# Layer 0's second norm: two down steps and the turning tile by tile, the first key block projected as token rows

## The chip, the cores and the metric

The kernel runs on one core of a Trainium2 chip. Its time is the device time of one execution, in microseconds (us); several executions are made and their median is given. The core's engines run side by side and are tied by semaphores only: TensorE (PE in rows; PEld is its weight load), VectorE (DVE), ScalarE (ACT), GpSimd (POOL) and SyncE (SP), which issues the loads. SBUF is the on-chip memory, PSUM the eight banks of 128 x 512 float32 words that TensorE writes.

## The reference

Two layers over x of 256 tokens x 1024, float32. Layer 0: an attention and an SSD mixer in parallel, a norm, a dense SwiGLU, a second norm. Layer 1: a dilated attention over 16 heads, a norm, a mixture of experts, a norm. The change is where layer 0 ends and layer 1 begins:

```python
def swiglu(x, w_in, w_down):
    g, u = jnp.split(x @ w_in, 2, axis=-1)
    return (jax.nn.silu(g) * u) @ w_down          # w_down: 2816 x 1024
...
        x = layer_norm(DEEPNORM_ALPHA * x + f, ln_ffn_g[l], ln_ffn_b[l])
...
def odd_mixer(x, w_qkv, w_out, rel_bias):
    q, k, v = jnp.split(x @ w_qkv, 3, axis=-1)    # w_qkv: 1024 x 3072
```

## The kernel before

The 256 tokens are two tiles of 128 (t = 0, 1) and each tile is worked in two halves of 512 columns. Every float32 operand of a large product is split into a high part and the rest (hi and lo), and one product is three matmuls, hi x hi, hi x lo, lo x hi (`mm3`).

Weights come in units of 128 x 2048, in one order that all engines follow. SyncE loads unit n into `raw`; ScalarE's `hi()` writes its high part to a slot of `w_hi`, VectorE's `lo()` the rest to `w_lo`. This is called a cut. There are three slots before the experts, so `hi()` of unit n waits until TensorE has used unit n - 3 (semaphore `w_used`, one count per unit, counted in order). TensorE's `arrive()` waits for the unit's `lo()`.

The dense SwiGLU has 11 steps of 256 hidden columns (0 to 10). A step is an up part, two units (gate in bank 4, value in bank 5), and a down part, one unit, which adds into banks 0 to 3: two banks a tile (`ffn_down`). The down part of step n is issued behind the up part of step n + 1, so at the end stand: up of 10, down of 9, down of 10. Between an up part and its down part ScalarE takes the silu, VectorE multiplies (L1208), ScalarE makes the high part (L740) and VectorE the low part (L1212, semaphore `aT_l`).

The norm (`layer_norm(1, ...)`) runs on VectorE tile by tile: residual add of a half (L992), statistics (L964), mean and variance, centring (L972), a reciprocal after ScalarE's square root (`norm_root`), scaling of two halves (L979), each of which releases `x_new`. TensorE turns x into xT with transposes against a unit matrix (L1498; `turn_x` and `turn_parts`), ScalarE copies it to `mT_hi` (L591), VectorE makes `mT_lo` (L893); xT is what the next projections read. While TensorE has to wait it issues filler, products of zeros in bf16 (`pass_time`; a `zt` in the rows); `PAUSES[4]` says how many ahead of tile 0, ahead of tile 1 and after.

Then six blocks of 512 columns of q, k and v are projected (`ODD`), two units each. Kinds k and q come out transposed, as products of 256 tokens against 128 weight columns; kind v comes out as token rows, as products of 512 weight columns against 128 tokens. ScalarE evacuates each block (L606 for k, L619 for q, L603 for v), behind the cut that comes next. The logits of a group of heads begin inside the first v block and need k and q.

Of the kernel before, what the change touches and what calls it, by code (L numbers as in the profile page):

```python
# [8 lines left out]
F32 = mybir.dt.float32  # L9
F32R = mybir.dt.float32r  # L10
BF16 = mybir.dt.bfloat16
ALU = mybir.AluOpType
# [3 lines left out]
P = 128  # L16
# [104 lines left out]
def trunk(nc, x, rel_bias, ln_mix_g, ln_mix_b, ln_ffn_g, ln_ffn_b, even_w_in, even_conv_w,  # L121
# [11 lines left out]
    with ExitStack() as ctx:  # L133
# [81 lines left out]
        work_o = area(14336, 2048)  # L215
        mix_o = area(4096, TT * D).rearrange("p (t c) -> p t c", t=TT)
# [82 lines left out]
        ln_seq = sem("ln_seq")  # L299
        s_act = sem("s_act")  # L300
# [37 lines left out]
        ODD = [("k", 1024), ("q", 0), ("v", 2048), ("k", 1536), ("q", 512), ("v", 2560)]  # L338
        PIECES = {"v": 2, "z": 2, "k": 2, "q": 4, "x": 2}
# [12 lines left out]
        TR_BANKS = [[4, 5, 6, 7], [4, 5], [0, 1, 4, 5], [4, 5, 0, 1], [4, 5, 6, 7], [2, 3], [4, 5], [4, 5, 6, 7]]  # L352
# [18 lines left out]
        def bank_of(n):  # L371


            return 2 if n in (len(EVEN) - 2, len(EVEN) - 1) else 2 * (n % 2)
# [192 lines left out]
        def _(act):  # L567
# [24 lines left out]

            def project_evac(n):
# [3 lines left out]
                for b in range(2):  # L597
# [3 lines left out]
                    elif kind == "v":  # L601
                        at = c0 - (1024 if even else 2048)
                        act.activation((v_e if even else v_o)[:, b, at:at + 512], src, ACT.Copy).then_inc(proj_sb, 1)  # L603
                    elif kind == "k":
# [149 lines left out]
            norm_root(1, 0)  # L754
            norm_root(1, 1)
            transposed_hi(4)
# [111 lines left out]
        def _(dve):  # L868
# [27 lines left out]

            def conv(i):
# [56 lines left out]
            def layer_norm(n, add, between=None):  # L954
# [5 lines left out]
                for t in range(TT):  # L960
                    for half in range(2):
                        mine(add(t, half))
                        settle()
                        mine(dve.bn_stats(stat[:, t, half, :], xn[:, t, 512 * half:512 * half + 512]))  # L964
                    settle()
# [296 lines left out]
            mine(dve.tensor_copy(lg[:, 0, :], ps[:, 0, 0:TT * NE]))  # L1262
# [187 lines left out]
        def _(pe):  # L1450
# [50 lines left out]

            def project(n, fresh=None, before=None):
# [3 lines left out]
                for half in range(2):  # L1506
                    for j in range(4 if kind in TRANSPOSED else 2):
# [11 lines left out]
                        for k in range(4):  # L1519
# [4 lines left out]
                            if fresh is not None and j == 0:  # L1524
                                parts_ready(fresh, kc)
# [494 lines left out]
```

## Time and profile before

| | |
|---|---|
| median of 3 executions | 1518.08 us (1516.9 to 1518.51) |
| profiled execution | 1519.91 us, span 1518.1 us |
| mean granted TensorE clock of it | 0.994 |
| TensorE busy | 1481.0 us, 98% |
| VectorE busy | 1170.8 us, 77% |
| ScalarE busy | 976.0 us, 64% |

The span is what the trace covers; the rows below give times from its start. The place of the change is 386 to 437 us. PEclk is the clock that TensorE was granted, in tenths of 2.4 GHz on the page and as a share in tables of stretches. A row's bracket gives the idle time of the engine ahead of it and what ended it. Matmuls are pipelined: the next starts before the one ahead ends, so the distance between starts is what one costs.

### The profile page before, as it was taken

The numbers are of one execution on the slowest core, as the hardware profiler recorded it, in microseconds if no ns is written. First come the engines' busy times: TensorE is split into PE (matmuls) and PEld (weight loads), VectorE is DVE, ScalarE is ACT, GpSimd is POOL, SyncE is SP. The second block draws the span as 40 slices with busy tenths as digits, with TensorE's granted clock in tenths as the row PEclk, the third lists the DMA queues.
The fourth block names the chain that finished last, engine by engine and source line by source line (L and its number), as shares of the span: only waits on it lengthen the run. The fifth ranks groups of instructions, "written<-read, shape, count | busy, mean of one in ns | idle before, by whom it ended". The sixth has DMA issues, their size and how long they took to land.

```text
span 1518.1 us, 20910 instructions
## 1 busy us (share of the span) xinstructions
PE 1481.0 (98%) x7878; PEld 1266.3 (83%) x7878; DVE 1170.8 (77%) x893; ACT 976.0 (64%) x796; POOL 40.1 (3%) x41
## 2 busy tenths in 40 slices
PE   8999999999999999999999999999999999999996
PEld 7898789999788778888888888888888888888885
DVE  4689774454644589988888897898898888978997
ACT  4565534343355457787777777777778678767764
POOL 2000100000000010000000000000000000000020
PEclk9999999999999999999999999999999999999998
DMA  9543389556453249999999999999999999999992
GB/s 343 197 138 104 120 314 357 166 181 205 167 166 114 85 147 413 403 407 380 393 375 371 398 374 368 400 376 368 402 372 365 402 382 350 410 393 361 381 402 113
DMA packets 152970, 461.61 MB, mean 304 GB/s; under 512 B 7424, under 2 KB 30144, under 8 KB 152929
## 3 DMA queue, kind: packets, MB, share of 16 engines
q1 hardware_dynamic: 147056, 439.45, 77.3%
q0 software_dynamic: 5872, 21.61, 3.9%
q8 instruction: 27, 0.44, 0.1%
q14 instruction: 15, 0.11, 0.0%
HBM read 444.71 MB, written 16.32 MB: 304 GB/s over the span
## 4 chain that ended last, share of the span: by engine, by line
PE 91%; DVE 6%; ACT 2%; issue 1%; DMA 0%; SPq 0%; DVEq 0%; ACTq 0%
PE ps L1461 88%; PE ps L1939 2%; DVE w_lo L887 1%; ACT w_hi L584 1%; DVE stat L964 0%; PE ps L1917 0%; DVE t_lo L893 0%; DMA xn<-in_x_dram 0%; DVE xn L992 0%; PE ps L1563 0%; DVE xn L972 0%; DVE xn L979 0%; ACT arena L619 0%; ACT arena L640 0%; PE ps L1498 0%
## 5 line engine op out<-in xcount | busy, mean ns | idle before, releaser
L887 DVE TENSOR_TENSOR w_lo<-raw,w_hi 128x2048 fp32r<-128x2048 f32 x240 | 541.0, 2285 | 85.6 <-ACT w_hi L584 85.2
L584 ACT ACTIVATE w_hi<-raw 128x2048 fp32r<-128x2048 f32 x240 | 452.3, 1915 | 133.7 <-PE ps L1461 115.2
L887 DVE TENSOR_TENSOR spare<-raw,spare 128x2048 fp32r<-128x2048 f32 x168 | 378.4, 2286 | 70.9 <-ACT spare L584 69.9
L1461 PE MATMUL ps<-spare,t_hi 128*128 128x512 f32 x1344 | 415.5, 390 | 0.0
L1461 PE MATMUL ps<-w_hi,t_hi 128*128 128x512 f32 x872 | 343.1, 394 | 5.1 <-ACT arena L600 2.9
L584 ACT ACTIVATE spare<-raw 128x2048 fp32r<-128x2048 f32 x168 | 318.1, 1917 | 42.7 <-PE ps L1461 25.3
L1461 PE MATMUL ps<-w_hi,t_lo 128*128 128x512 f32 x872 | 339.8, 390 | 0.0
L1461 PE MATMUL ps<-w_lo,t_hi 128*128 128x512 f32 x872 | 339.5, 389 | 0.0
L1461 PEld LDWEIGHTS ps<-spare,t_hi 128*128 128x128 f32 x1344 | 251.2, 188 | 51.5
L1461 PE MATMUL ps<-spare,t_lo 128*128 128x512 f32 x672 | 261.8, 390 | 0.0
L1461 PE MATMUL ps<-t_hi,w_hi 128*128 128x256 f32 x672 | 193.0, 287 | 4.2 <-DVE w_lo L1105 1.7
L1461 PEld LDWEIGHTS ps<-w_hi,t_hi 128*128 128x128 f32 x872 | 163.8, 188 | 39.1 <-issue 3.3
L1461 PEld LDWEIGHTS ps<-w_hi,t_lo 128*128 128x128 f32 x872 | 163.7, 188 | 34.6
L1461 PE MATMUL ps<-t_hi,w_lo 128*128 128x256 f32 x672 | 191.5, 285 | 0.0
L1461 PE MATMUL ps<-t_lo,w_hi 128*128 128x256 f32 x672 | 191.5, 285 | 0.0
L1461 PEld LDWEIGHTS ps<-w_lo,t_hi 128*128 128x128 f32 x872 | 163.9, 188 | 32.6
L1461 PEld LDWEIGHTS ps<-spare,t_lo 128*128 128x128 f32 x672 | 126.1, 188 | 26.5
L1461 PEld LDWEIGHTS ps<-t_hi,w_hi 128*128 128x128 f32 x672 | 130.4, 194 | 6.0 <-issue 2.5
L1461 PEld LDWEIGHTS ps<-t_lo,w_hi 128*128 128x128 f32 x672 | 130.4, 194 | 0.4
L1461 PEld LDWEIGHTS ps<-t_hi,w_lo 128*128 128x128 f32 x672 | 130.3, 194 | 0.0
L823 ACT ACTIVATE t_hi<-ps 128x1024 fp32r<-128x1024 f32 (+1 forms) x32 | 29.5, 921 | 99.9 <-PE ps L1939 99.9
L1208 DVE TENSOR_TENSOR arena<-arena,ps 128x512 f32<-128x512 f32 x11 | 7.6, 688 | 76.8 <-PE ps L1461 76.8
(240 smaller groups left out, 911.3 us busy)
## 6 DMA issues: line engine op xcount, KB each, us to landing
raw<-in_moe_w_in_dram SPq DMA_DIRECT2D x224, 1024.0 KB, 7.7
raw<-in_moe_w_down_dram SPq DMA_DIRECT2D x112, 1024.0 KB, 8.4
raw<-in_ffn_w_in_dram SPq DMA_DIRECT2D x22, 1024.0 KB, 5.4
raw<-in_even_w_in_dram SPq DMA_DIRECT2D x17, 1024.0 KB, 11.7
raw<-in_odd_w_qkv_dram SPq DMA_DIRECT2D x12, 1024.0 KB, 5.1
raw<-in_ffn_w_down_dram SPq DMA_DIRECT2D x11, 1024.0 KB, 5.2
rows_by_slot<-arena POOLq DMA_DIRECT2D x1, 8704.0 KB, 33.7
raw<-in_even_w_out_dram SPq DMA_DIRECT2D x6, 1024.0 KB, 4.8
```

The costliest lines, as they stand in the source:

```text
L584: act.activation(cut_hi[cut_slot(n)], raw[:, n % RAW, :], ACT.Copy).then_inc(hi_done, 1)
L823: act.activation(gT_hi[n][:, 0:STEPS[n]].rearrange("p (b s) -> p b s", b=banks), ps[:, 6:6 + banks, :], ACT.Copy).then_inc(aT_h, 1)
L887: dve.tensor_tensor(cut_lo[slot], raw[:, n % RAW, :], cut_hi[slot].bitcast(F32), ALU.subtract).then_inc(lo_done, 1)
L1208: dve.tensor_tensor(a_sb, s_sb, ps[:, 5, :], ALU.mult).then_inc(a_dve, 1)
L1461: return pe.matmul(o, a, b, start=start, stop=True, skip_group_check=True)
L1939: ins = pe.transpose(ps[:, 6 + c // 4, c % 4 * P:c % 4 * P + P], a_w[:, c * P:c * P + P], ident)
```

## The change

- The last two down parts go tile by tile: tile 0 of step 9, tile 0 of step 10, then tile 1 of both. Each step's slot is given back after its tile 1.
- x is turned tile by tile. Tile 0 is turned right behind the down parts, into banks 4 and 5; tile 1 inside the first key block, behind 9 fillers, into 6 and 7. The other fillers of this place are gone. ScalarE and VectorE copy and split one half of one tile at a time (128x4x128), VectorE the first of them between the statistics of tile 1's first half and its second add.
- The first key block is of a new kind r: token rows, like v, so that it can begin with tile 0's first half. It is evacuated to `k_rows` and turned afterwards: TensorE transposes it ahead of the second half of q (`turn_keys`), ScalarE copies it to `kT_o` (`turned_keys`).
- The banks of the odd blocks change places (0, 1 against 2, 3), and with them the banks of the later turning, of the output projection and of the router's logits.

```diff
-        ODD = [("k", 1024), ("q", 0), ("v", 2048), ("k", 1536), ("q", 512), ("v", 2560)]
-        PIECES = {"v": 2, "z": 2, "k": 2, "q": 4, "x": 2}
+        ODD = [("r", 1024), ("q", 0), ("v", 2048), ("k", 1536), ("q", 512), ("v", 2560)]
+        PIECES = {"v": 2, "z": 2, "k": 2, "r": 2, "q": 4, "x": 2}
...
-        OUT_BANKS = [[2, 3, 6, 7], [0, 1, 2, 3], [0, 1, 2, 3]]
-        PAUSES = {0: [(3, 6), (3, 6), (3, 2)], 3: [(4, 0), (2, 9), (2, 0)], 4: [(6, 3), (0, 14), (2, 0)]}
+        OUT_BANKS = [[2, 3, 6, 7], [0, 1, 2, 3], [2, 3, 0, 1]]
+        PAUSES = {0: [(3, 6), (3, 6), (3, 2)], 3: [(4, 0), (2, 9), (2, 0)]}
...
+            if n >= len(EVEN):
+                return 2 * ((n + 1) % 2)
...
+            def tile_hi(t, half):
+                n = 2 * t + half
+                act.wait_ge(tr_ps, TR_BEFORE[4] + n + 1)
+                act.activation(mT_hi[:, 4 * half:4 * half + 4, t * P:t * P + P], ps[:, 4 + n, :].rearrange("p (c s) -> p c s", c=4),
+                               ACT.Copy).then_inc(tr_hi, 1)
+            def turned_keys():
+                act.wait_ge(kr_ps, 1)
+                for b in range(2):
+                    act.activation(kT_o[:, 2 * b:2 * b + 2, :], ps[:, 6 + b, :].rearrange("p (c s) -> p c s", c=2), ACT.Copy).then_inc(k_sb, 1)
...
             hi()
             hi()
-            norm_root(1, 0)
-            norm_root(1, 1)
-            transposed_hi(4)
+            for t in range(TT):
+                norm_root(1, t)
+                for half in range(2):
+                    tile_hi(t, half)
...
+                if u == 3:
+                    turned_keys()
...
-            layer_norm(1, residual(1))
-
-            transposed_lo(4)
+            layer_norm(1, residual(1), inside=lambda: tile_lo(0, 0))
+            tile_lo(1, 0)
+            tile_lo(0, 1)
             lo()
+            tile_lo(1, 1)
...
+            def turn_tile(t):
+                for half in range(2):
+                    pe.wait_ge(x_new, 2 * TT + 2 * t + half + 1)
+                    for c in range(4):
+                        col = 512 * half + c * P
+                        ins = pe.transpose(ps[:, 4 + 2 * t + half, c * P:c * P + P], xn[:, t, col:col + P], ident)
+                    ins.then_inc(tr_ps, 1)
...
+                            if kind == "r" and k == 0:
+                                pe.wait_ge(tr_lo, TR_BEFORE[4] + [[1, 2], [3, 4]][half][j])
...
-            ffn_down(0, last=True)
-            turn_x(4, TT)
+            ffn_up()
+            ffn_down(0)
+            ffn_up()
+            held = []
+            for buf in (1, 0):
+                pe.wait_ge(aT_l, t_c.up())
+                held.append(arrive())
+                for half in range(2):
+                    ins = down_rows(buf, held[-1], 0, half)
+                    if buf == 0:
+                        ins.then_inc(wout_ps, 1)
+            for buf, slot in zip((1, 0), held):
+                for half in range(2):
+                    ins = down_rows(buf, slot, 1, half)
+                    if (buf, half) == (0, 0):
+                        ins.then_inc(wout_ps, 1)
+                ins.then_inc(w_used, 1)
+            turn_tile(0)
...
+                if (u - UNITS_EVEN, part) == (0, 1):
+                    pass_time(1, 9)
+                    turn_tile(1)
+                if (u - UNITS_EVEN, part) == (3, 0):
+                    turn_keys()
```

How this moves instructions is shown at three places. First ScalarE, from the two cuts of the first key block (`w_hi`) to the next cut. Before:

```order
L584 ACTIVATE w_hi<-raw 128x2048 [waits w_used,raw_in3]
L584 ACTIVATE w_hi<-raw 128x2048 [waits w_used,raw_in4]
L658 ACT_TABLE_LOAD
L658 ACTIVATE rstd<-rstd 128x1 [waits ln_var] x2
L591 ACTIVATE t_hi<-ps 128x512 [waits tr_ps] x4
L584 ACTIVATE w_hi<-raw 128x2048 [waits w_used,raw_in5]
```

And of the change (the same `hi()` is L590 there, `norm_root` L677):

```order
L590 ACTIVATE w_hi<-raw 128x2048 [waits w_used,raw_in3]
L590 ACTIVATE w_hi<-raw 128x2048 [waits w_used,raw_in4]
L677 ACT_TABLE_LOAD
L677 ACTIVATE rstd<-rstd 128x1 [waits ln_var]
L602 ACTIVATE t_hi<-ps 128x4x128 [waits tr_ps] x2
L677 ACTIVATE rstd<-rstd 128x1 [waits ln_var]
L602 ACTIVATE t_hi<-ps 128x4x128 [waits tr_ps] x2
L590 ACTIVATE w_hi<-raw 128x2048 [waits w_used,raw_in5]
```

The two cuts and the table load stand where they stood; the copies of tile 0 came between the roots. The second place is VectorE, from the scaling of tile 0 (the first row; `stat` is a half's statistics) to the cut among the splits, of the change:

```order
L1010 SCALAR_TENSOR_TENSOR xn<-xn,rstd,arena 128x512
L1023 SCALAR_TENSOR_TENSOR xn<-xn,ps 128x512 [waits wout_ps]
L993 BN_STATS stat<-xn 128x6 [waits dve_seq]
L923 TENSOR_TENSOR t_lo<-ps,t_hi 128x4x128 [waits tr_hi]
L1023 SCALAR_TENSOR_TENSOR xn<-xn,ps 128x512 [waits w_used]
L993 BN_STATS stat<-xn 128x6 [waits dve_seq]
...
L1010 SCALAR_TENSOR_TENSOR xn<-xn,rstd,arena 128x512
L923 TENSOR_TENSOR t_lo<-ps,t_hi 128x4x128 [waits tr_hi] x2
L909 TENSOR_TENSOR w_lo<-raw,w_hi 128x2048 [waits hi_done]
L923 TENSOR_TENSOR t_lo<-ps,t_hi 128x4x128 [waits tr_hi]
```

The split of tile 0's first half (`t_lo`) came between the two adds of tile 1, and the cut of the second key unit went between the splits; before, four splits stood together behind the norm and the cut behind them. The third place is TensorE, from tile 0 of step 10 (`aT_hi` is that step's activation) into the first key block, of the change:

```order
L1493 MATMUL ps<-w_hi,aT_hi 128x512 [waits lo_done,aT_l]
...
L1540 MATMUL ps<-con,xn 128x128 [waits x_new]
L1540 MATMUL ps<-con,xn 128x128 x3
...
L1493 MATMUL ps<-w_hi,t_hi 128x512 [waits tr_lo,lo_done,proj_sb]
...
L1493 MATMUL ps<-zt 128x512 x9
L1540 MATMUL ps<-con,xn 128x128 [waits x_new]
...
L1493 MATMUL ps<-w_hi,t_hi 128x512 [waits tr_lo,lo_done]
```

The 14 fillers between the turnings are gone, and 12 key products and 9 fillers stand between them now.

## Rows read from the trace of the kernel before

**Rows 1.** The page: busy time; granted clock in 40 slices of the span.
```profile
PE 1481.0 (98%) x7878; PEld 1266.3 (83%) x7878; DVE 1170.8 (77%) x893; ACT 976.0 (64%) x796; POOL 40.1 (3%) x41
...
PEclk9999999999999999999999999999999999999998
```

**Rows 2.** Stretches: length; busy PE, PEld, DVE, ACT, POOL; clock; DMA share; GB/s.
```profile
397.11:406.28 9.17, 6.47 (x35) 3.27 (x34) 8.46 (x16) 1.68 (x5) 1.04 (x2) 1.00 0.01 2
406.28:413.70 7.42, 7.42 (x49) 7.42 (x50) 6.04 (x5) 2.38 (x3) 0.06 (x1) 0.77 0.70 237
```

**Rows 3.** Timeline of TensorE: start, length, engine, line, operation, out<-in, shape, count, idle.
```profile
386.08 0.28 PE L1461 MATMUL ps<-t_hi,w_lo 128*128 128x256 f32 x1
386.20 0.40 PE L1461 MATMUL ps<-w_hi,t_hi 128*128 128x512 f32 x1
...
391.67 0.39 PE L1461 MATMUL ps<-w_hi,aT_hi 128*128 128x512 f32 x1
...
397.11 0.82 PE L1461 MATMUL ps<-zt 128*128 128x512 bf16 x3
398.55 1.32 PE L1498 MATMUL ps<-con,xn 128*128 128x128 f32 x8 [0.61 <-DVE xn L979]
399.70 3.19 PE L1461 MATMUL ps<-zt 128*128 128x512 bf16 x14
404.33 1.32 PE L1498 MATMUL ps<-con,xn 128*128 128x128 f32 x8 [1.45 <-DVE xn L979]
406.28 0.55 PE L1461 MATMUL ps<-t_hi,w_hi 128*128 128x256 f32 x1 [0.62 <-DVE t_lo L893]
...
430.90 0.40 PE L1461 MATMUL ps<-w_hi,t_hi 128*128 128x512 f32 x1
...
435.45 1.16 PE L1461 MATMUL ps<-arena 128*128 128x128 f32 x8 [1.65 <-ACT arena L619]
```

**Rows 4.** Timeline of VectorE over the norm.
```profile
389.28 0.68 DVE L1212 TENSOR_TENSOR aT_lo<-arena,aT_hi 128x512 fp32r<-128x512 f32 x1
389.88 2.28 DVE L887 TENSOR_TENSOR w_lo<-raw,w_hi 128x2048 fp32r<-128x2048 f32 x1
393.23 0.69 DVE L992 SCALAR_TENSOR_TENSOR xn<-xn,ps 128x512 f32<-128x512 f32 x1 [1.07 <-PE ps L1461]
...
397.74 1.41 DVE L979 SCALAR_TENSOR_TENSOR xn<-xn,rstd,arena 128x512 f32<-128x512 f32 x2
399.07 0.68 DVE L992 SCALAR_TENSOR_TENSOR xn<-xn,ps 128x512 f32<-128x512 f32 x1
...
400.39 0.67 DVE L992 SCALAR_TENSOR_TENSOR xn<-xn,ps 128x512 f32<-128x512 f32 x1
...
403.52 1.42 DVE L979 SCALAR_TENSOR_TENSOR xn<-xn,rstd,arena 128x512 f32<-128x512 f32 x2
405.44 2.48 DVE L893 TENSOR_TENSOR t_lo<-ps,t_hi 128x512 fp32r<-128x512 f32 x4 [0.50 <-ACT t_hi L591]
```

**Rows 5.** Timeline of ScalarE over the norm.
```profile
391.93 1.92 ACT L584 ACTIVATE w_hi<-raw 128x2048 fp32r<-128x2048 f32 x1 [2.29 <-PE ps L1461]
393.87 1.28 ACT L658 ACT_TABLE_LOAD   x1
...
404.81 2.06 ACT L591 ACTIVATE t_hi<-ps 128x512 fp32r<-128x512 f32 x4 [2.35 <-PE ps L1498]
...
413.88 1.92 ACT L584 ACTIVATE w_hi<-raw 128x2048 fp32r<-128x2048 f32 x1 [5.21 <-PE ps L1461]
```

**Rows 6.** Two more stretches with their granted clock, columns as in rows 2.
```profile
431.00:437.00 6.00, 4.35 (x24) 3.43 (x23) 2.58 (x2) 5.45 (x6) 0.00 (x0) 1.00 0.58 178
...
549.60:553.00 3.40, 3.40 (x15) 2.52 (x15) 2.79 (x9) 0.00 (x0) 0.00 (x0) 0.51 0.15 63
```

**Rows 7.** A table load of ScalarE and the operation behind it.
```profile
139.41 1.28 ACT L662 ACT_TABLE_LOAD   x1
140.70 0.84 ACT L662 ACTIVATE arena<-arena 128x768 f32<-128x768 f32 x1
```

More of the change, by code:

```diff
@@ L895, in transposed_lo, with tile_lo @@
                                       ALU.subtract).then_inc(tr_lo, 1)
+            def tile_lo(t, half):
+                n = 2 * t + half
+                part = (slice(None), slice(4 * half, 4 * half + 4), slice(t * P, t * P + P))
+                dve.wait_ge(tr_hi, TR_BEFORE[4] + n + 1)
+                dve.tensor_tensor(mT_lo[part], ps[:, 4 + n, :].rearrange("p (c s) -> p c s", c=4), mT_hi[part].bitcast(F32),
+                                  ALU.subtract).then_inc(tr_lo, 1)
             def conv(i):
@@ L952, in attention, with layer_norm @@
                 return maxima, finish
-            def layer_norm(n, add, between=None):
+            def layer_norm(n, add, between=None, inside=None):
                 if n == 3:
@@ L964, in layer_norm @@
                         mine(dve.bn_stats(stat[:, t, half, :], xn[:, t, 512 * half:512 * half + 512]))
+                        if (t, half) == (1, 0) and inside:
+                            inside()
                     settle()
@@ L1500, in turn_parts, with turn_keys @@
                             ins.then_inc(tr_ps, 1)
+            def turn_tile(t):
[5 more added lines that the diff above has]
+                    ins.then_inc(tr_ps, 1)
+            def turn_keys():
+                pe.wait_ge(proj_sb, pieces_by[len(EVEN)])
+                for c in range(4):
+                    for t in range(TT):
+                        ins = pe.transpose(ps[:, 6 + c // 2, c % 2 * SEQ + t * P:c % 2 * SEQ + t * P + P], k_rows[:, t, c * P:c * P + P], ident)
+                ins.then_inc(kr_ps, 1)
             def project(n, fresh=None, before=None):
@@ L1792, in ffn_up, with down_rows, ffn_down @@
                     ins.then_inc(w_used, 1)
-            def ffn_down(buf, first=False, last=False):
+            def down_rows(buf, slot, t, half, first=False):
+                w = [a[slot].rearrange("p (k n) -> p k n", k=2) for a in (cut_hi, cut_lo)]
+                cols = slice(512 * half, 512 * half + 512)
+                for k in range(2):
+                    toks = slice(k * SEQ + t * P, k * SEQ + t * P + P)
+                    ins = mm3(ps[:, 2 * t + half, :], fT_hi[buf][:, toks], fT_lo[buf][:, toks], w[0][:, k, cols], w[1][:, k, cols],
+                              start=first and k == 0)
+                return ins
+            def ffn_down(buf, first=False):
                 pe.wait_ge(aT_l, t_c.up())
                 slot = arrive()
-                w = [a[slot].rearrange("p (k n) -> p k n", k=2) for a in (cut_hi, cut_lo)]
                 for t in range(TT):
                     for half in range(2):
-                        cols = slice(512 * half, 512 * half + 512)
-                        for k in range(2):
-                            toks = slice(k * SEQ + t * P, k * SEQ + t * P + P)
-                            ins = mm3(ps[:, 2 * t + half, :], fT_hi[buf][:, toks], fT_lo[buf][:, toks], w[0][:, k, cols], w[1][:, k, cols],
-                                      start=first and k == 0)
-                        if last and (t, half) != (1, 1):
-                            ins.then_inc(wout_ps, 1)
+                        ins = down_rows(buf, slot, t, half, first)
                 ins.then_inc(w_used, 1)
@@ L1885, in _ @@
                             pe.wait_ge(xr_act, 2 * t + kc // 4 + 1)
-                    ins = mm(ps[:, 0, t * NE:t * NE + NE], xT_r[:, t, kc * P:kc * P + P], rout[:, kc, :], start=(t == 0 and kc == 0))
+                    ins = mm(ps[:, 2, t * NE:t * NE + NE], xT_r[:, t, kc * P:kc * P + P], rout[:, kc, :], start=(t == 0 and kc == 0))
             ins.then_inc(rt_ps, 1)
-            pass_time(2, 10)
+            pass_time(0, 10)
             pe.wait_ge(rt_dve, 2)
```

18 lines of the change are left out of this document (12 added, 6 removed).

## The prediction, as it was made before any run of the changed kernel

> **What bounds the kernel now.** I read the page first. TensorE is busy for 98% of the span and its clock is granted in full in nearly every slice [rows 1]; so work saved elsewhere counts only where TensorE stands still, issues filler, or runs at its low clock. The table of two stretches shows such a place [rows 2]: between the last down product and the first key product lie 9.17 us, and the 7.42 us after them ran at a mean granted clock of 0.77. TensorE's own rows say what the 9.17 us hold [rows 3]: 3 fillers, 8 transposes, 14 fillers, 1.45 us idle, 8 transposes, 0.62 us idle. VectorE's rows show the chain that sets this length [rows 4]: it starts at 393.23, when tile 0's first half is multiplied, goes through both tiles to 404.94 without a pause, then splits the turned tiles. ScalarE's rows show a cut of weights at 391.93 that waits for TensorE, and the table load for the norm's square root behind it [rows 5].
>
> I compare the time between two points that both kernels have: the end of the last up product, 386.20, and the start of the first value projection, 430.90 [rows 3]. Before, that is 44.70 us. Behind it the order is the same with banks renamed, so the difference there is the difference in all.
>
> **Unit costs, all from rows.** A product of 512 columns starts every 0.227 us (24 of them from 391.67 to 397.11), one of 256 columns every 0.12 (386.08 to 386.20); 8 transposes take 1.15 (398.55 to 399.70); a filler starts every 0.215 ((3.19 - 0.82) / 11) [rows 3]. The k and q projections are 192 products of 256 columns, 23.04 us; they took 430.90 - 406.28 = 24.62, so the low clock cost 1.58.
>
> **The change, step by step.** I walk the new order with these numbers.
> 1. *Last two down steps.* Tile 0 of step 9 is 12 products, 386.20 to 388.92. Tile 0 of step 10 comes next, 2.72 us sooner than before. It needs the lower half of step 10's activation, which VectorE finishes only at 389.96, since a weight cut stands between the gate and it [rows 4]. That order is unchanged, so TensorE waits until 390.06: 1.14 us that step 9's second tile used to hide. The last 36 products run to 398.22, against 397.11.
> 2. *Tile 0's square root.* VectorE could start the norm when its next cut ends, 389.88 + 2.28 = 392.16, and be at the scaling 4.51 us later as before (393.23 to 397.74), at 396.67. But ScalarE still has the second cut of key weights ahead of the root, and that cut waits for step 9's slot [rows 5]. Step 9 now holds its slot until its tile 1 is done: 390.06 + 24 x 0.227 = 395.50. Before, the cut started 0.26 us after that point (391.67 to 391.93), and from its start to the end of the table load took 3.22 us [rows 5]. So the root runs at 398.99 and takes 0.2; scaling starts at 399.39, and TensorE gets x 0.81 us later (397.74 to 398.55 before [rows 3, 4]), at 400.20. It is idle from 398.22, with no filler there: 1.98 us. Queued behind the cut on ScalarE are the root, the copies of the turned tile and the next cuts; for the root VectorE waits, for the copies VectorE and then TensorE.
> 3. *Turning tile 0.* VectorE adds tile 1's first half and takes its statistics before it splits the turned half: 1.33 us from scaling to add (397.74 to 399.07), 1.32 to the next instruction (399.07 to 400.39) [rows 4], so the split starts at 402.04. From a split's start to the first product were 0.84 us (405.44 to 406.28): the key projection starts at 402.88. TensorE fills 1.15 us of this with transposes and idles 1.5.
> 4. *First 12 key products, 9 fillers*: to 405.60 and 407.54. VectorE's second add comes 0.63 us after the split's start; from that add to tile 1's scaling took 3.13 us (400.39 to 403.52), then 0.81: x is ready at 406.61. The fillers overshoot by 0.9.
> 5. *Turning tile 1's first half, copy, split.* Four transposes 0.58, their tail 0.19, then 0.63 (404.81 to 405.44) and 0.84: 409.78. The remaining 36 products end at 417.94. The second half of them needs the second weight cut, which VectorE can do from 410.2 to 412.5 and TensorE wants at 412.50: just hidden.
> 6. *Keys as rows.* 48 products of 512 columns are 10.88 us, 96 of 256 are 11.52: 0.64 saved, already in the walk. Against it stand 8 transposes, 1.15, ahead of q's second half; ScalarE has evacuated the rows by about 421.5 and TensorE comes there at 423.7, so no wait. q takes 11.52. The value projection starts at 417.94 + 11.52 + 1.15 = 430.61.
>
> The other edits cost nothing. ScalarE gains two copies of 128x512, 0.6 us each; it waits 5.21 us for TensorE at the cut of 413.88 and likewise at the next ones [rows 5], which covers them; without that cover they would be 1.2 us. TensorE's stall of 1.65 us for q's evacuation ahead of the first logits [rows 3] hangs on the end of q and stays. The swap renames banks: the router's bank and its fillers move together. Weight loads of the key stage are issued up to 3 us later, behind VectorE's cuts; they are not what any wait here ends on.
>
> **The clock.** The walk at full clock gives 430.61 against 430.90: -0.29 us. But the 430.90 has 1.58 us of low clock in it, and the walk none. Before, the clock was granted in full up to 406.28 and was low in part of the next stretch, mean 0.77 [rows 2]; what TensorE had done ahead was 8 transposes and 2.07 us of idleness in 3.4 us [rows 3]. It stayed full through a single 1.65 us stall between dense products, and was at 0.51, the 1.2 GHz level, from 549.60 to 553.00, in the router's part [rows 6]. The new order has 4.66 us (398.22 to 402.88) with nothing but 8 transposes, 3.5 us of them idle. It looks like the first case, only longer, so I expect the low level on the first key products. It delays the fillers, which overshoot already, and so all that follows. Bounds: 0 (no fall), and 3.4 (two stays like the one of 3.4 us in [rows 6], at half speed). I take one fall at the price it had before, 1.6.
>
> **Sum.** -0.29 + 1.6 = +1.3 us. The profiled execution took 1519.91 us with a span of 1518.1; the median of the runs is 1518.08. Forecast: 1518.08 + 1.3 = 1519.4 us. About 0.2%, 3.04 us, is what a measurement of this kernel can tell from no change.
>
> **The rivals.**
> - *The clock stays up* (0.22): -0.3 us, 1517.8. For it: products come sooner after the transposes. Against it: the fall at 406.28 needed less.
> - *Tile 0's norm is hidden as laid out* (0.06). If the cut did not hold the root, scaling would start at 396.7, TensorE would turn tile 0 at 398.22 without a gap, ScalarE's copy would end at 399.6 and products start near 400.4, 2.5 us sooner: 1515.3. Against it: ScalarE's order keeps the cut ahead of the root, and [rows 5] show that very cut waiting for TensorE.
> - *Slower* (0.1): the clock is low twice, on products and fillers both: -0.3 + 3.4 = +3.1, 1521.2. It decides from 3.3 us lost to the clock on. For it: the stretch of little work is longer than before's; against it: 12 products and 9 fillers follow at once.
> - *A dearer table load* (0.03). The load is now on the path. Elsewhere the operation behind a load starts 1.29 us after it (139.41 to 140.70 [rows 7]), which step 2 uses. If 1.4 us more passed behind it, the sum would be +2.7, 1520.8. The Trainium skill (ScalarE: Activation LUTs, "What ACT_TABLE_LOAD costs") gives a drain of about 1.38 us beside the load's 1.283. The trace agrees on the load and shows no drain behind it.
>
> The forecast has 0.55. The remaining 0.04 is a clock that falls or stays up at a later idle stretch because it comes at another moment, up to 1.6 us each way. The likeliest case's own range is 1518.3 to 1520.7; over the cases the range is 1516.2 to 1521.6. Faster by over 0.2% (under 1515.0) 0.04, slower (over 1521.1) 0.1, within 0.86.
>
> **What would show it.** In the profile of the changed kernel: TensorE waits about 1.1 us for VectorE's split of the activation ahead of step 10's tile 0; ScalarE's second cut starts only when step 9's tile 1 is done, with table load and root behind it, and VectorE's reciprocal waits some 2.7 us for the root; TensorE idles about 2 us and then 1.4 us around the first turning; granted clock 0.5 over most of the first 12 key products; no wait at the turning of the keys; the same 1.65 us ahead of the first logits. I am wrong if the root comes within 1 us of the variance, if the first key product starts before 401 or after 405, or if anything beyond the first logits changes by more than 1.6 us.

## The result, and the profile after

The changed kernel takes 1521.47 us (median of 20 runs, 1519.73 to 1523.66), the kernel before 1518.45 us on the same chip (20 runs, 1516.5 to 1519.85). The ratio is 1.0021, with a 95% interval of 1.0015 to 1.0027: 3.0 us slower, 2.3 to 4.1. The forecast was 1519.4, +1.3, and "within 0.2%" at 0.86. The time lies in the predicted range, 0.13 us short of its upper end, but the loss is more than twice the forecast's and just over what a measurement can tell.

The page of the changed kernel, rows as in [rows 1], shows next to nothing of it: busy shares within one per cent of those before, and the same nines.

```profile
PE 1477.5 (97%) x7825; PEld 1261.7 (83%) x7830; DVE 1170.3 (77%) x893; ACT 976.9 (64%) x798; POOL 40.0 (3%) x41
...
PEclk9999999999999999999999999999999999999998
```

So the place itself has to be read. First TensorE's timeline of the changed kernel, from the last up product to the first logits. Its rows answer to [rows 3]. This execution reaches the end of the up products at 384.70, 1.50 us sooner than that of before. One cause lies far ahead of the change: the profile of before had its clock at the low level for 3.4 us from 13.8 us on, and this one had not; another profile of the changed kernel that had such a stretch, from 12.9 on, reaches the same point at 385.89. To compare with the prediction's times, add 1.50. A few records of matmuls are missing from every trace; so 9 fillers can stand as x8.

```profile
384.58 0.28 PE L1493 MATMUL ps<-t_hi,w_lo 128*128 128x256 f32 x1
384.70 0.40 PE L1493 MATMUL ps<-w_hi,t_hi 128*128 128x512 f32 x1
...
388.52 0.50 PE L1493 MATMUL ps<-w_hi,aT_hi 128*128 128x512 f32 x1 [0.91 <-DVE aT_lo L1243]
...
398.82 1.32 PE L1540 MATMUL ps<-con,xn 128*128 128x128 f32 x8 [1.85 <-DVE xn L1010]
401.49 0.77 PE L1493 MATMUL ps<-w_hi,t_hi 128*128 128x512 f32 x1 [1.35 <-DVE t_lo L923]
402.06 0.63 PE L1493 MATMUL ps<-w_lo,t_hi 128*128 128x512 f32 x1
402.48 0.63 PE L1493 MATMUL ps<-w_hi,t_lo 128*128 128x512 f32 x1
...
406.32 0.63 PE L1493 MATMUL ps<-w_hi,t_lo 128*128 128x512 f32 x1
407.19 1.96 PE L1493 MATMUL ps<-zt 128*128 128x512 bf16 x8 [0.24 <-issue]
408.99 1.04 PE L1540 MATMUL ps<-con,xn 128*128 128x128 f32 x8
411.00 0.50 PE L1493 MATMUL ps<-w_hi,t_hi 128*128 128x512 f32 x1 [0.97 <-DVE t_lo L923]
...
425.14 1.04 PE L1548 MATMUL ps<-con,arena 128*128 128x128 f32 x8
...
431.76 0.40 PE L1493 MATMUL ps<-w_hi,t_hi 128*128 128x512 f32 x1
...
436.40 0.79 PE L1493 MATMUL ps<-arena 128*128 128x128 f32 x5 [1.74 <-ACT arena L638]
```

There are three waits that are new or longer than before: 0.91 us ahead of step 10's tile 0 (none before), 1.85 ahead of the first turning (0.61 before, behind three fillers), 1.35 ahead of the first key product (0.62 before). Then look at the distance between product starts: 0.42 to 0.43 us from 402.06 on, where [rows 3] have 0.227 for the same shape. That is TensorE at half its clock. The key products stay so through all 12 of them, and the fillers begin so too.

The table of stretches, columns as in [rows 2], says it directly:

```profile
396.81:401.49 4.68, 1.47 (x10) 0.87 (x9) 3.61 (x7) 2.15 (x4) 0.00 (x0) 0.89 0.00 0
400.50:407.30 6.80, 5.57 (x13) 4.09 (x15) 5.17 (x10) 0.48 (x2) 1.10 (x2) 0.50 0.00 0
```

Between the last down product and the first key product are 4.68 us with 8 transposes and little else (1.47 us busy). The clock falls at 400.5, still inside that stretch, and stays at 0.50, the 1.2 GHz level, for 6.8 us. Before, it was low there for about 3.4 us.

VectorE's timeline of the changed kernel, rows that answer to [rows 4]:

```profile
387.78 0.68 DVE L1243 TENSOR_TENSOR aT_lo<-arena,aT_hi 128x512 fp32r<-128x512 f32 x1
388.38 2.28 DVE L909 TENSOR_TENSOR w_lo<-raw,w_hi 128x2048 fp32r<-128x2048 f32 x1
...
397.81 0.16 DVE L1006 RECIPROCAL rstd<-rstd 128x1 f32<-128x1 f32 x1 [2.88 <-ACT rstd L677]
398.01 1.42 DVE L1010 SCALAR_TENSOR_TENSOR xn<-xn,rstd,arena 128x512 f32<-128x512 f32 x2
400.67 0.67 DVE L923 TENSOR_TENSOR t_lo<-ps,t_hi 128x512 fp32r<-128x512 f32 x1
404.40 1.41 DVE L1010 SCALAR_TENSOR_TENSOR xn<-xn,rstd,arena 128x512 f32<-128x512 f32 x2
410.25 1.29 DVE L923 TENSOR_TENSOR t_lo<-ps,t_hi 128x512 fp32r<-128x512 f32 x2 [4.44 <-ACT t_hi L602]
```

And ScalarE's, which answer to [rows 5]:

```profile
394.35 1.92 ACT L590 ACTIVATE w_hi<-raw 128x2048 fp32r<-128x2048 f32 x1 [6.22 <-PE ps L1493]
396.28 1.28 ACT L677 ACT_TABLE_LOAD   x1
397.58 0.20 ACT L677 ACTIVATE rstd<-rstd 128x1 f32<-128x1 f32 x1
```

VectorE stands 2.88 us ahead of the reciprocal, with the norm's numbers ready, for a root that ScalarE has behind a cut of weights and a table load; that cut itself waited 6.22 us for TensorE to free the slot.

### The profile page after: what moved, and what is told of

The parts are those of the page before. It is cut to its first block, busy times and chain, and to the rows that moved or that the text cites. A ratio compares the mean times of both kernels' runs of the same rounds, so it can differ in the third digit from the quotient of the medians.

```text
span 1518.7 us, 20806 instructions
## 1 busy us (share of the span) xinstructions
PE 1477.5 (97%) x7825; PEld 1261.7 (83%) x7830; DVE 1170.3 (77%) x893; ACT 976.9 (64%) x798; POOL 40.0 (3%) x41
## 4 chain that ended last, share of the span: by engine, by line
PE 91%; DVE 5%; ACT 2%; issue 1%; DMA 0%; SPq 0%; DVEq 0%; ACTq 0%
PE ps L1493 88%; PE ps L2016 2%; DVE w_lo L909 1%; ACT w_hi L590 1%; PE ps L1994 0%; DMA xn<-in_x_dram 0%; PE ps L1615 0%; DVE t_lo L915 0%; DVE stat L993 0%; ACT arena L638 0%; DVE xn L1010 0%; DVE xn L1023 0%; ACT arena L659 0%; DVE xn L1003 0%; PE ps L1530 0%
## 5 line engine op out<-in xcount | busy, mean ns | idle before, releaser
L590 ACT ACTIVATE w_hi<-raw 128x2048 fp32r<-128x2048 f32 x240 | 452.4, 1915 | 130.5 <-PE ps L1493 108.2
L1493 PE MATMUL ps<-w_hi,t_hi 128*128 128x512 f32 x888 | 350.8, 395 | 7.4 <-ACT arena L617 2.9
L1493 PE MATMUL ps<-w_hi,t_lo 128*128 128x512 f32 x888 | 347.2, 391 | 0.0
L1493 PE MATMUL ps<-w_lo,t_hi 128*128 128x512 f32 x888 | 346.7, 390 | 0.0
L590 ACT ACTIVATE spare<-raw 128x2048 fp32r<-128x2048 f32 x168 | 318.1, 1916 | 44.1 <-PE ps L1493 22.6
L1493 PEld LDWEIGHTS ps<-w_hi,t_lo 128*128 128x128 f32 x888 | 167.3, 188 | 35.5
L1493 PE MATMUL ps<-t_hi,w_hi 128*128 128x256 f32 x640 | 182.5, 285 | 3.6 <-DVE w_lo L1136 1.7
L1493 PE MATMUL ps<-t_hi,w_lo 128*128 128x256 f32 x640 | 181.2, 283 | 0.0
L1493 PE MATMUL ps<-t_lo,w_hi 128*128 128x256 f32 x640 | 181.1, 283 | 0.0
L1493 PEld LDWEIGHTS ps<-t_hi,w_hi 128*128 128x128 f32 x640 | 122.8, 192 | 5.2 <-DVE w_lo L1136 2.0
L1493 PEld LDWEIGHTS ps<-t_lo,w_hi 128*128 128x128 f32 x640 | 122.8, 192 | 0.4
L1493 PEld LDWEIGHTS ps<-t_hi,w_lo 128*128 128x128 f32 x640 | 122.8, 192 | 0.0
```

The costliest lines, as they stand in the source:

```text
L590: act.activation(cut_hi[cut_slot(n)], raw[:, n % RAW, :], ACT.Copy).then_inc(hi_done, 1)
L1493: return pe.matmul(o, a, b, start=start, stop=True, skip_group_check=True)
```

## The experiments

Each kernel is read in two ways. The first is its time against the kernel before on the same chip. The second is the interval of the prediction, from the end of the last up product to the first value projection, in its profiled execution. The interval is sharper, since the low clock comes and goes at other places of the program and scatters whole executions by some us either way. All in one table; "low there" is how long the clock stood at 0.50 inside the interval. The last column is the granted clock of whole executions, the mean over all that were timed; for before it is the mean of 81 executions that were timed beside the experiments. A step of 0.001 in it is 1.5 us of full clock.

| kernel | median us | ratio to before, 95% | interval us | low there us | clock, all executions |
|---|---|---|---|---|---|
| before, first profile | 1518.45 | 1 | 44.70 | 3.4 | 0.9951 |
| the change | 1521.47 | 1.0021 [1.0015, 1.0027] | 47.06 | 6.8 | 0.9932 |
| fillers at both gaps | 1519.98 | 1.0013 [1.0003, 1.0022] | 44.36 | 0 | 0.9940 |
| root ahead of the cut | 1517.05 | 0.9997 [0.9987, 1.0006] | 41.78 | 0 | 0.9938 |
| no fillers at all | 1520.57 | 1.0013 [1.0003, 1.0023] | 45.22 | 6.8 | 0.9925 |
| gate behind the cut | 1519.36 | 1.0014 [1.0004, 1.0023] | 44.72 | 3.4 | 0.9929 |
| banks only | 1518.44 | 1.0002 [0.9993, 1.0011] | 44.59 | 3.4 | 0.9948 |
| down steps only | 1521.28 | 1.0017 [1.0006, 1.0028] | 44.95 | 0 | 0.9937 |
| keys as rows only | 1518.58 | 1.0000 [0.9991, 1.0009] | 43.43 | 0 | 0.9945 |
| 8 fillers in the first gap | 1518.16 | 0.9998 [0.9989, 1.0008] | 44.34 | 0 | 0.9950 |
| 5 fillers in the second gap | 1519.07 | 0.9999 [0.9989, 1.0008] | 45.46 | 3.4 | 0.9949 |
| mended version | 1514.59 | 0.9980 [0.9971, 0.9989] | 40.25 | 0 | 0.9950 |

**Fillers at both gaps.** Eight fillers ahead of the turning of tile 0, and five behind it.

```diff
+            pass_time(6, 8)
             turn_tile(0)
+            pass_time(6, 5)
```

> The change, with 8 fillers ahead of the turning of tile 0 and 5 behind it, into bank 6; nothing else. In the profile of the changed kernel the interval from the last up product to the first value projection was about 47.1 us against 44.7 before, and the clock was at its low level from 400.5 to 407.3. Theory C (the clock): the loss is the low level, brought on by the stretch from 396.8 to 401.5 that holds only 8 transposes. Then fillers in it keep the clock up, the chain of the norm stays as long, and the interval falls to about 44.4 us: about the time of the kernel before, 0 to -0.5 us against it. Rival W (the waits): what costs is the idle time itself, fillers don't shorten the chain, and the interval stays near 47, +2.4 to +3 us against before.

TensorE's timeline:

```profile
396.85 1.90 PE L1493 MATMUL ps<-zt 128*128 128x512 bf16 x8
398.85 1.32 PE L1540 MATMUL ps<-con,xn 128*128 128x128 f32 x8
400.01 1.24 PE L1493 MATMUL ps<-zt 128*128 128x512 bf16 x5
401.52 0.47 PE L1493 MATMUL ps<-w_hi,t_hi 128*128 128x512 f32 x1 [0.27 <-DVE t_lo L923]
...
404.35 2.12 PE L1493 MATMUL ps<-zt 128*128 128x512 bf16 x9
```

The key products come at the same moment as in the changed kernel (401.52 against 401.49), since VectorE is what they wait for. But 12 of them take 2.83 us (to 404.35) instead of 5.26 (406.32 + 0.43 - 401.49). The stretch over products and fillers had its clock in full:

```profile
401.52:408.31 6.79, 5.81 (x29) 3.88 (x30) 4.93 (x10) 1.58 (x4) 1.10 (x2) 1.00 0.10 31
```

The interval is 44.36 where the walk of the prediction gives 44.41 at full clock. So the walk's total holds to 0.05 us, and the low clock costs 47.06 - 44.36 = 2.70 us in the changed kernel. The time of whole executions missed what was expected: it fell only to +2.0 us (+0.5 to +3.3). The profiled execution had 13.7 us of low clock in the router's part, between 540.00 and 553.70, far behind the change, and the granted clock of all ten executions is 0.9940 against 0.9951 before. That is 1.7 us of full clock; in the profile all of the low clock lay outside the interval.

**Root ahead of the cut.** ScalarE's second cut goes behind tile 0's root and copies.

```diff
             hi()
-            hi()
             for t in range(TT):
                 norm_root(1, t)
...
+                if t == 0:
+                    hi()
```

> The change, with ScalarE's second cut of the first key block moved behind the square root and the copies of tile 0; no filler added. Both theories expect tile 0's scaling to start about 2.8 us sooner, near 395.2 in the changed kernel's time, and TensorE to turn tile 0 without a gap. Theory W (the waits): this is worth these 2.5 us and no more, -2.5 us against the change, interval about 44.6. Theory C (the clock): the stretch with only transposes also shrinks from 4.7 to about 2.2 us, so one of the two low stays or both go as well: interval 41.7 to 43.5, -1.2 to -3 us against the kernel before. What would speak against the sizing of the step: the cut, now behind the copies, becomes the new wait at the second half of the key block.

ScalarE's timeline, and then TensorE's:

```profile
396.32 0.20 ACT L677 ACTIVATE rstd<-rstd 128x1 f32<-128x1 f32 x1 [4.34 <-DVE rstd L1000]
400.02 1.08 ACT L602 ACTIVATE t_hi<-ps 128x512 fp32r<-128x512 f32 x2 [3.50 <-PE ps L1541]
400.99 1.91 ACT L590 ACTIVATE w_hi<-raw 128x2048 fp32r<-128x2048 f32 x1
```

```profile
399.38 1.04 PE L1541 MATMUL ps<-con,xn 128*128 128x128 f32 x8
401.48 0.47 PE L1494 MATMUL ps<-w_hi,t_hi 128*128 128x512 f32 x1 [1.07 <-DVE t_lo L924]
```

The releaser of the root is now VectorE's variance, no longer a cut. The transposes have no bracket, so nothing was waited for; one wait of 1.07 us is left, and the clock did not fall. Interval 41.78: 2.58 below the change at full clock. This is the prediction's second rival ("tile 0's norm is hidden as laid out"), which put 2.5 us on it. It would have come true with one line moved, in the interval; in time the kernel is 0.5 us under before (-2.0 to +0.9), less than the 1.2 to 3 that the theory of the clock gave, and the clock of its ten executions is low too, 0.9938.

**No fillers at all.**

```diff
-                    pass_time(1, 9)
+                    pass_time(1, 0)
```

> The change without the 9 fillers between the first 12 key products and the turning of tile 1. Theory C as refined: at the low clock the 12 products end 3.8 us less the fillers' time after x is ready, so the fillers are only delay (2.2 us in the changed kernel's profile), and leaving them out gives about -2 us against the change, interval about 45. Rival: the fillers are what ended the low stay, and without them it lasts on through the turning and the rest of the key block (36 products, each up to 0.2 us dearer): interval 47 or more, 0 to +3 us against the change.

```profile
406.22 0.63 PE L1493 MATMUL ps<-w_hi,t_lo 128*128 128x512 f32 x1
406.64 1.45 PE L1540 MATMUL ps<-con,xn 128*128 128x128 f32 x8
409.07 0.50 PE L1493 MATMUL ps<-w_hi,t_hi 128*128 128x512 f32 x1 [0.97 <-DVE t_lo L923]
```

TensorE's rows show the second turning right behind the last product, without a wait, and the clock was low from 400.7 to 407.5, just as with the nine fillers. So they neither hold the clock nor cover anything in the changed kernel. The interval is 45.22, 1.84 shorter. (In time this kernel is still 2.0 us above before; its profile had 17.1 us of low clock in the router's part.) The fillers were laid out for a place that products at half the clock had already passed.

**Gate behind the cut.** VectorE does one more weight cut ahead of the gate in the loop, not between gate and split; the gate then waits for the unit two back.

```diff
-                dve.wait_ge(w_used, unit.at(1))
+                dve.wait_ge(w_used, unit.at(back))
...
                     lo()
-                    ffn_gate()
                     lo()
+                    ffn_gate(2)
                     act_lo(a_sb, buf)
```

> The change with VectorE's weight cut ahead of the gate, not between the gate and the split of the activation, in every step of the feed-forward loop. Both theories: the 0.91 us wait ahead of step 10's tile 0 goes, as the cut's high part is ready 3 us before the gate; the loop itself is bound by TensorE and keeps its 16.98 us a step. Since step 9's slot, the second cut and the root hang on that wait too, all moves by it: -0.9 to -1.1 us against the change, clock loss as before (interval about 46).

VectorE's timeline, the gate and the split of the activation:

```profile
384.74 0.69 DVE L1239 TENSOR_TENSOR arena<-arena,ps 128x512 f32<-128x512 f32 x1 [1.11 <-PE ps L1493]
...
386.13 0.69 DVE L1243 TENSOR_TENSOR aT_lo<-arena,aT_hi 128x512 fp32r<-128x512 f32 x1 [0.70 <-ACT aT_hi L759]
```

The split comes 1.39 us behind the gate. The wait of 0.91 us ahead of step 10's tile 0 is gone. Both waits around the turning remain, as TensorE's timeline shows, and yet the clock was low for 3.4 us only, 400.6 to 404.0:

```profile
397.39 1.32 PE L1540 MATMUL ps<-con,xn 128*128 128x128 f32 x8 [1.85 <-DVE xn L1010]
400.06 0.47 PE L1493 MATMUL ps<-w_hi,t_hi 128*128 128x512 f32 x1 [1.35 <-DVE t_lo L923]
```

```profile
400.60:404.00 3.40, 3.40 (x9) 2.66 (x8) 3.29 (x7) 0.20 (x1) 0.00 (x0) 0.50 0.00 0
```

The interval is 2.34 shorter than the change's, of which 0.9 is the wait, as expected, and the rest the shorter fall, which was not. So the same two bare gaps brought 6.8 us of low clock in the changed kernel and 3.4 in this one, without any filler; why, the runs don't show. In time it is 2.1 us above before (0.6 to 3.5).

**The parts alone.** Three kernels take the kernel before and do one part: the banks, the two down steps, the keys as rows.

```diff
-        OUT_BANKS = [[2, 3, 6, 7], [0, 1, 2, 3], [0, 1, 2, 3]]
+        OUT_BANKS = [[2, 3, 6, 7], [0, 1, 2, 3], [2, 3, 0, 1]]
...
+            if n >= len(EVEN):
+                return 2 * ((n + 1) % 2)
```

> The kernel before with the bank swap alone (odd blocks, turning, output projection, router logits and their fillers). Theory C (all of the loss lies between the last up product and the first value projection: waits of about 1.3 us and the clock): no difference, -0.5 to +0.5 us, and the router's part keeps its clock losses. Rival B (banks): the first profiles show low-clock stays of up to 14 us from 540 us on, in the router's part, in three kernels that have the swap; if the swap is what prolongs them, this kernel alone is 1 to 2 us slower than before.

```diff
+            for buf in (1, 0):
...
+                for half in range(2):
+                    ins = down_rows(buf, held[-1], 0, half)
...
+            for buf, slot in zip((1, 0), held):
+                for half in range(2):
+                    ins = down_rows(buf, slot, 1, half)
...
             turn_x(4, TT)
```

> The kernel before with its last two down steps tile by tile, everything else as before (x turned by turn_x, fillers kept). By the waits: the 0.9 us wait ahead of step 10's tile 0, and the second weight cut and the square root held until step 9's tile 1 is done, so tile 0's scaling starts 1.8 us later than the kernel before (near 399.5) and tile 1's with it: interval 44.7 + 1.8 = 46.5 us, +1.5 to +2 us in time. Rival: the early end of tile 0 is a gain as laid out, scaling about 1 us sooner, -1 us.

```diff
-        ODD = [("k", 1024), ("q", 0), ("v", 2048), ("k", 1536), ("q", 512), ("v", 2560)]
+        ODD = [("r", 1024), ("q", 0), ("v", 2048), ("k", 1536), ("q", 512), ("v", 2560)]
...
+                if (u - UNITS_EVEN, part) == (3, 0):
+                    turn_keys()
```

> The kernel before with the first key block as token rows and turned afterwards, all else as before. 48 products of 512 columns for 96 of 256: -0.64 us; 8 transposes of the keys: +0.85 to +1.15 us; no new wait: +0.2 to +0.5 us in the interval, not to be told from none in time. Rival: ScalarE's two extra copies delay q's evacuation and so the first logits: +1.2 us more, the wait ahead of them 2.9 us and not 1.65.

The banks did nothing: 44.59 with one low stretch, against 44.70 with one. The keys as rows cost 0.3 us in the interval (43.43 against 43.12 for before less its 1.58 us of low clock), and nothing that whole executions can tell. The down steps alone cost 44.95 - 43.12 = 1.83 us in the interval, as expected; the 46.5 that was forecast for the whole interval had counted on before's low clock, and there was none here. In time they cost 2.6 us (+0.9 to +4.3), and this profile, with the banks as before, had 13.7 us of low clock in the router's part. VectorE's timeline of that kernel, and under it TensorE's, show the wait of the prediction's step 2 in the order of before; TensorE waits 1.19 us here and not 1.85, since the three fillers of before still stand ahead of its turning:

```profile
397.87 0.16 DVE L975 RECIPROCAL rstd<-rstd 128x1 f32<-128x1 f32 x1 [2.88 <-ACT rstd L658]
```

```profile
398.88 1.32 PE L1498 MATMUL ps<-con,xn 128*128 128x128 f32 x8 [1.19 <-DVE xn L979]
```

The reciprocal waits the same 2.88 us. So the root behind the cut belongs to the down steps' new order, not to the turning tile by tile.

**Both kernels again.** One profile each, twice, to see whether the low clock comes the same way every time.

> The changed kernel once more, one look. The first profiles show low-clock stays of 3.4 or 6.8 us that begin at moments which differ by parts of a microsecond against the program. Theory C: the loss around 397 to 407 us is there in this execution too, one or two stays, interval from the last up product to the first value projection 45.5 to 47.1 us, against 44.4 with fillers in the gap. Rival: it is a matter of that one execution, and the interval is 44.4.

> The kernel before once more, one look. If the stay of 3.4 us behind its norm is there in every execution, the interval is 44.7 us again; if it hangs on the moment, it is 43.1 us (44.70 less the 1.58 us that the low clock cost) in some. Theory C in its last form says the latter: the median of before then holds less than 1.58 us for it, and that is part of why the changed kernel lost more against the median than the 2.4 us between the two profiles.

> The changed kernel a third time, one look, as the second: interval 45.5 to 47.1 us with one or two stays by theory C, 44.4 by the rival.

> The kernel before a third time, one look, as the second: interval 44.7 us with a stay or 43.1 without; the alternative to 43.1 and 44.7 is a stay that falls partly into idle time, between the two.

The change: 47.17 and 47.19, the clock low for 6.8 us both times (400.5 to 407.3, 402.0 to 408.8). Before: 44.48 with 3.4 us low, and 43.17 with none. The stretches behind the first key product of before, in these two executions (one fence each), answer to the second of [rows 2]:

```profile
405.68:413.10 7.42, 7.42 (x51) 7.42 (x52) 6.05 (x5) 2.42 (x4) 0.06 (x1) 0.80 0.73 238
```

```profile
405.67:411.43 5.76, 5.76 (x48) 5.76 (x49) 5.76 (x5) 2.39 (x3) 0.06 (x1) 1.00 0.65 195
```

The same program, at the same moment of the span (405.67, 405.68), once with the clock at 0.80 and once at 1.00. The two waits ahead of it are the same too, 1.44 and 0.62 us against 1.45 and 0.62 in [rows 3]. A profile of before therefore does not have *the* interval but one of two.

**The two groups of fillers apart.** What was still open was which gap brings the clock down, the one ahead of the transposes or the one behind.

> The change with 8 fillers ahead of the turning of tile 0 only. The stretch without filler or product shrinks from 4.7 us to about 2.7 (turning and the wait behind it), less than the 3.4 us after which the kernel before had a stay in two profiles of three. Theory C: at most one stay, interval 44.4 to 46; in time 0.5 to 2 us under the change. Rival: the fillers are too light to hold the clock, or the stay is set off by the turning and the products' late start alone: two stays, 47.1 us as before.

> The change with 5 fillers behind the turning of tile 0 only. The gap ahead of the turning (1.9 us) and the 8 transposes stay bare, 3.1 us in a row, about as long as the bare stretch of the kernel before (3.4). Theory C: one stay or none, interval 44.4 to 46. Rival as for the other: two stays, 47.1 us.

With the eight ahead alone, the 1.35 us gap behind the transposes stayed and the clock was full in the stretches on both sides of the first key product:

```profile
397.90:404.09 6.19, 4.65 (x24) 2.62 (x23) 3.61 (x7) 3.64 (x5) 0.00 (x0) 1.00 0.02 8
404.09:406.91 2.82, 2.82 (x12) 2.14 (x13) 2.72 (x6) 0.20 (x1) 0.00 (x0) 1.00 0.00 0
```

With the five behind alone, it was low once:

```profile
402.70:406.10 3.40, 3.26 (x9) 1.97 (x9) 3.30 (x7) 0.84 (x3) 0.00 (x0) 0.50 0.00 0
```

With the 1.85 us gap ahead of the turning filled, the fall was gone in both kernels that fill it; with the gap behind filled, it was half as long. But this does not show that the first gap is the one that counts. The kernel with the gate behind the cut fills neither and had a fall just as short. Each kernel has one profile, and in these two it was the slowest of ten executions (1522.97 and 1522.70 us, clock 0.991; the other nine of each stood at 0.994 to 0.996). And in time the two can't be told apart: 0.9998 and 0.9999, mean clock 0.9950 and 0.9949. What is shown is that either group alone brings the kernel back to the time of before, 3.4 us under the change where 0.5 to 2 were expected of the first, and brings back the clock of whole executions with it. Why both together stand at 1.0013 and 0.9940 is open.

**The mended version.** The change with the root ahead of the cut, the gate behind the cut, five fillers behind the first turning and five instead of nine later.

```diff
-            hi()
...
+                if t == 0:
+                    hi()
...
-                    ffn_gate()
                     lo()
+                    ffn_gate(2)
...
             turn_tile(0)
+            pass_time(6, 5)
...
-                    pass_time(1, 9)
+                    pass_time(1, 5)
```

> The change with three edits: the second weight cut behind tile 0's root and copies, VectorE's weight cut ahead of the gate in the loop, 5 fillers behind the turning of tile 0 and 5 in place of 9 ahead of tile 1's. By the waits: 2.5 us for the root, 0.9 for the activation, 0.9 for fillers; interval 42.5 (measured with the first edit alone) - 0.9 - 0.9 = 40.7 us with the clock up, against 43.1 for the kernel before with its clock loss taken out: 2.4 us faster than before. Rival: with fewer fillers the clock falls more often, and half of this is given back.

```profile
396.44 1.32 PE L1541 MATMUL ps<-con,xn 128*128 128x128 f32 x8
...
399.11 0.47 PE L1494 MATMUL ps<-w_hi,t_hi 128*128 128x512 f32 x1 [0.27 <-DVE t_lo L924]
...
401.93 1.25 PE L1494 MATMUL ps<-zt 128*128 128x512 bf16 x5
403.01 1.13 PE L1541 MATMUL ps<-con,xn 128*128 128x128 f32 x8
405.03 0.50 PE L1494 MATMUL ps<-w_hi,t_hi 128*128 128x512 f32 x1 [0.88 <-DVE t_lo L924]
```

In these rows TensorE waits 0.27 and 0.88 us; the changed kernel waited 0.91, 1.85, 1.35 and 0.97. The clock stayed up there. The interval is 40.25; 40.7 was expected, from 42.5 for the root's edit alone, where its profile has 41.78. It is 3.0 us faster than before (ratio 0.9980; 1.7 to 4.4 us), and the only one that beats it by more than the interval of its measurement. The mean clock of its executions is before's, 0.9950 against 0.9951, so this gain is in the waits.

## Why the prediction was wrong: step by step

**Steps 1 to 3, the waits: right.** With 1.50 us added to the times of the changed kernel, against the walk:

| event | walk | measured |
|---|---|---|
| step 10's tile 0 starts | 390.06 | 390.02 |
| last down product ends | 398.22 | 398.31 |
| root of tile 0 | 398.99 | 399.08 |
| scaling of tile 0 | 399.39 | 399.51 |
| first turning | 400.20 | 400.32 |
| split of tile 0 | 402.04 | 402.17 |
| first key product | 402.88 | 402.99 |

No line is off by more than 0.13 us. The causes are the ones named: releasers aT_lo, xn and t_lo in TensorE's brackets, and a reciprocal that waits 2.88 us (2.7 predicted) for the root. In step 2 the table load and the operation behind it are 1.30 us apart (396.28 to 397.58), as in [rows 7] (1.29), and the operation starts as the load ends. Had the drain of the Trainium skill (ScalarE: Activation LUTs, "What ACT_TABLE_LOAD costs") followed, root and scaling would have come 1.4 us later than seen; the trace agrees with that page's 1283 ns for the load and shows no drain, so the rival of the dearer load is out.

**Steps 4 to 6: right at full clock.** The kernel with fillers in both gaps measures 44.36 and the one with the first group alone 44.34, where the walk has 44.41. The parts of it are less exact than the sum: in the kernel with both groups the 36 products of step 5 take 8.38 us and not 8.17, and the 8 transposes of the keys 0.79 and not 1.15, and such errors cancel. Keys as rows need no wait at their turning (425.14 has no bracket). The wait ahead of the first logits is 1.74 us against 1.65 before.

**"The clock": the term that failed.** It had the right place and sign, and the wrong size: one fall at the price that it had before, 1.6 us. In three profiles of three the changed kernel was at the low level for 6.8 us, over all 12 key products and the start of the fillers, and paid 47.06 - 44.36 = 2.70 us. What I had weighed was that the stretch with little work was longer than before's, 4.66 us with nothing but transposes; I used it for the question whether the clock falls, and not for how long. Nor did the products right behind it bring the clock back, which was the argument against the rival: 12 products at half clock without a gap stood in the low stretch. That rival, "low twice", had 0.10; it had the length right, 2 x 3.4 us. That its +3.1 us is also what came out is in part luck. It put 3.4 us on the clock and said that it decides from 3.3 lost; 2.70 were lost, since the clock fell at 400.50 and TensorE stood idle until 401.49. The error of the base, below, made up the rest.

**"Sum": the base was one execution.** The -0.29 compares a walk at full clock with an interval that holds 1.58 us of low clock, and the +1.6 then cancels what before does not always pay. Over three profiles before averages (44.70 + 44.48 + 43.17) / 3 = 44.12, of which 43.12 to 43.17 are left at full clock. In full: +1.24 us from waits at equal clock (44.36 - 43.12), 2.70 from the clock, less the 1.0 that before pays on average: 2.9 us, and by the means of the intervals 47.14 - 44.12 = 3.0. The forecast's 1.3 lacks 1.1 us for the longer fall and 0.6 for the base. That leads from +1.3 to +3.0, and the measured difference is 3.0. So close an agreement is luck in part, since the 44.12 rests on three profiles, and two of them stand at a mean clock of 0.994, as only 8 of 81 executions of before do (60 stand at 0.995, 13 at 0.996). How often before pays its 1.58 us is not known.

**What whole executions say, and what is not settled.** The granted clock of whole executions bears out that the clock is the larger part of the loss: 0.9932 over 20 executions of the change, none above 0.994, against 0.9951 before. That is 2.8 us of full clock. The intervals have (6.8 - 2.3) / 2 = 2.3 in the same measure, half the low time of the change less the mean of before's three profiles. Both are more than the 1.7 that the clock costs in the account above, as a low clock costs nothing where TensorE idles.

The clock also falls at other places, at 13 to 17 us, at 161 to 168 and in the router's part between 537 and 558 us, for lengths that differ from one profile to the next. In the router's part it was 3.4 us in before's first profile, 6.8 in its third, 13.7 with fillers in both gaps and 10.2 with the second group alone. These falls are the likely reason why intervals and times part: fillers in both gaps leave the interval at +0.2 us against before's mean, but the time is +2.0 (clock of all executions 0.9940); the root ahead of the cut has -2.3 in the interval and -0.5 in time (0.9938); five fillers in the second gap have +1.3 in the interval of an untypical execution and -0.2 in time (0.9949). The swapped banks are not what makes them longer: the run with banks only had 3.4 us there, and the down steps alone, with the banks of before, had 13.7. Whether a kernel's timing moves these falls, or chance does, one profile for each kernel can't tell.

## What to carry to other kernels

When a norm is moved closer to the last products, follow the small operation in its middle, here a square root, through the queue of the engine that does it; a weight cut that waits for a slot holds it, and moving that one cut was worth 2.6 us of the interval, more than the whole change cost in waits. Ask of a fall of the clock not only whether it comes but how long it may last, and price it by the products that then run at half speed. Take an interval for the base from several profiles of the kernel before, or take the low clock out of both sides, and look at the granted clock of all executions to see whether the profiled one is typical.

## What the runs showed of the hardware

The clock fell here at short gaps: 1.85 and 1.35 us around 8 transposes brought it down for 6.8 us in three profiles of three, and in the one without the nine fillers, but for 3.4 us with the gate behind the cut (one profile); the 1.44 to 1.45 and 0.62 us of before brought it down for 3.4 us in two of three. The Trainium skill (TensorE: Matmul & The Clock Gate, "A second HAM failure mode: psum-queue depth-cycling") tells of a kernel in which short idle moments between groups of matmuls are enough for the clock to switch back and forth; the trace agrees, in that gaps of 1.85 and 1.35 us were enough.

At the low level the 512-column products start 0.427 us apart (402.06 to 406.32 for 10 of them), at the high level 0.227. With 8 fillers, bf16 products of zeros, ahead of the transposes the stretch stayed at 1.00 in the one profile of it, the 1.35 us gap behind them included.

The low stretches read here lasted 3.4, 6.8, 10.2, 13.7 and 17.1 us. Twelve products without a gap between them did not end the one of 6.8 us.
